# Norms tile by tile, an overlapped start of the experts, and PE masks in a two-layer diffusion step

### What is the reference?

```python
for l in range(DEPTH):                                   # 2
    hp, hs = modulate(xp, g_norm[l, 0], sh1p, sc1p), modulate(xs, g_norm[l, 0], sh1s, sc1s)
    mp, ms = even_mixer(...) if l % 2 == 0 else odd_mixer(...)   # in-projection, attention, out-projection
    xp, xs = xp + gt1p * mp, xs + gt1s * ms
    hp, hs = modulate(xp, g_norm[l, 1], sh2p, sc2p), modulate(xs, g_norm[l, 1], sh2s, sc2s)
    xp, xs = xp + gt2p * peer_ffn(hp, ...), xs + gt2s * peer_ffn(hs, ...)

def modulate(x, g, shift, scale):
    return rms_norm(x, g) * (1.0 + scale) + shift

def window_attn(...):                                    # per block of 128 queries, 8 heads
    s_loc = where(abs(qpos - kpos) <= D_WINDOW, q @ k_local * scale, NEG_INF)
    p = softmax(concat([s_loc, q @ k_ctx * scale, sink]))
    return p_local @ v_local + p_ctx @ v_ctx

def one(xb):                                             # peer_ffn
    s = einsum('thcd,hckd->thck', (xb @ wq).reshape(...), subkeys)
    s1, i1 = top_k(s[:, :, 0], 16); s2, i2 = top_k(s[:, :, 1], 16)
    top_s, pos = top_k(all pairwise sums of s1, s2, 16)
    idx, gate = the pairs' numbers at pos, softmax(top_s)
    act = gelu(einsum('thkd,td->thk', u_tab[idx], xb)) * gate
    return einsum('thk,thkd->td', act, v_tab[idx])
```

### What was edited?

Three parts. (1) Norms: sum, root, scaling, transposition and evacuation are done per tile. PE starts the first projection chunk on a tile when that tile is laid; in layer 1 the order of tiles is 2, 3, 4, 0, 1, and the adding of the experts' outputs to x is done per tile among them. The second norm runs within the last half of the output projection, and `route` starts on four tiles and turns the fifth after its first product. The output is stored tile by tile. (2) Tail of `route` and start of the experts: of the last head's lookup VectorE does the row half and GpSimd the column half; the gate's softmax is started ahead of that; all `h_nat` copies go to ScalarE; the splits of the first tables and five of eight `h_hi` parts are made before the routing matrix, in the gate's region and in free columns of hT; PE runs two groups of expert products before the first value product, and four products that opened the output banks are gone. The memset of the gather sums moves behind the first eight gathers. The columns of the adaLN loads are awaited by ScalarE as well. (3) Attention of layer 1: the masks are added by PE products with the identity into the scores' banks, ScalarE reads the scores from PSUM for the exponentials and copies the transposed probabilities, and VectorE scales each head's output as it evacuates it. Cut to its core:

```diff
 _, _, gmat, gathered, h_nat = views(0, KD * TD, 2 * GROUP * TD, RGROUP * TD, GATHERS * D, NS * D)
...
+gate_r = rounded("gate_r", [P, 5, TD], "gate", 0)
+h_lo = [hT_r[:, k, T0:T] for k in range(KD)]
+h_hi = [gate_r[:, k, :] for k in range(5)] + [hT_r[:, 2 * k:2 * k + 2, 0:TD // 2] for k in range(3)]
...
+    def turn_x(i):
+        pe.wait_ge(*me.due("xn_ready"))
...
+    def wait_laid(i):
+        pe.wait_ge(sem["d_free"], laid[i]["d_full"])
+        pe.wait_ge(sem["a_free"], laid[i]["a_full"])
...
+        turn_x(0)
+        turn_x(1)
...
-            for t in range(NT):
-                to_d = (n * NT + t) % 2 == 0 and n != 2
+            for i, t in enumerate(tiles_of(l) if n == 0 else range(NT)):
+                if n == 0:
+                    wait_laid(i)
...
                               start=(k == 0), stop=(k == KD - 1))
                 last.then_inc(sem["d_full" if to_d else "a_full"], 1)
...
+    def attend_two(keys_of, masks):
...
+        for r in range(2):
+            for i, (at, mask) in enumerate(masks):
+                last = mm(out[r][:, at:at + P], ident, mask, start=False, stop=True, skip_group_check=True)
+                if i + 1 == len(masks):
+                    last.then_inc(sem["s_full"], 1)
...
+            last.then_inc(sem["d_full"], 1)
+        scores(0)
+        scores(2)
+        turn(0)
+        for h in range(NH):
+            if h + 1 < NH:
+                turn(h + 1)
+            if h % 2 == 0 and h + 4 < NH:
+                scores(h + 4)
+            product(h)
+            if between:
+                between(h)
...
+                if n and t:
+                    turn_x(t - 1)
...
-        copied()
-        pe.wait_ge(sem["subk_in"], 16 * (l + 1))
+        for t in range(4):
+            wait_laid(t)
...
+                if g == 0 and at:
+                    turn_x(4)
+                    wait_laid(4)
...
-        def experts(b, n):
...
             pe.wait_ge(sem["u_split"], n)
             for j in range(GROUP):
                 pe.wait_ge(sem["gelu_done"], (n - 1) * GROUP + (j + 1))
+                out = pair[:, j, 0:TD]
                 for k in range(KD):
+                    if first and j == 0:
+                        pe.wait_ge(sem["h_split"], KD * l + k + 1)
                     for i, (u, h) in enumerate(((u_hi, h_hi), (u_hi, h_lo), (u_lo, h_hi))):
-                        last = mm(pair[:, j, 0:TD], R(u[b][:, P * (KD * j + k):P * (KD * j + k + 1)]), R(h[:, k, :]),
-                                  start=(k == 0 and i == 0), stop=(k == KD - 1 and i == 2))
+                        last = mm(like(out, k if h is h_hi else 0), R(u[b][:, P * (KD * j + k):P * (KD * j + k + 1)]),
+                                  R(h[k]), start=(k == 0 and i == 0), stop=(k == KD - 1 and i == 2))
...
         n0 = l * NG + 1
         pe.wait_ge(sem["g_free"], G_AHEAD + (l + 1) * TD // 4)
-        pe.wait_ge(sem["h_split"], KD * (l + 1))
-        experts(0, n0)
+        experts(0, n0, first=True)
+        experts(1, n0 + 1)
         copied()
-        for out in outs_at:
-            mm(out, const[0:1, C_SEL + P:C_SEL + 2 * P], const[0:1, 0:512], start=True, stop=False, skip_group_check=True)
-        with pe.Fori(0, NG // 2 - 1) as i:
-            experts(1, i * 2 + (n0 + 1))
-            values(0, i * 2 + n0)
...
+    def tile_sum(t):
+        act.wait_ge(*me.due("x_tile"))
+        give(do(junk, x[:, t, :], ACT.Square, accum_out=stat[:, t:t + 1]), "ss_ready")
+        root(1, t)
...
-                give(do(probs2[:, h % 2, 0:n], soft_s[:, h % 2, 0:n], ACT.Exp, bias=bias,
+                out = pair[:, (marks[("odd", qt)]["s_full"] + h) % 4, :]
+                give(do(probs2[:, h % 2, 0:n], out[:, 0:n], ACT.Exp, bias=bias, scale=WIN_SCALE,
                         accum_out=sums[:, h:h + 1]), "p_ready")
...
+            soften(0)
+            soften(1)
+            copy_a(pT2[:, 0, 0:n], n)
             for h in range(NH):
-                soften(h)
...
+                if h + 2 < NH:
+                    soften(h + 2)
+                if h + 1 < NH:
+                    copy_a(pT2[:, (h + 1) % 2, 0:n], n)
...
+    def leading(k):
+        do(R(h_hi[k]), like(hT[:, k, T0:T], k), ACT.Copy).then_inc(sem["h_led"], 1)
...
+            leading(k)
+        first_tables(l)
+        do(sinks[:, 0:1], vecs[:, S_SINK:S_SINK + 1], ACT.Exp)
         act.wait_ge(*me.due("gate_in"))
         give(do(fin_v, fin_v, ACT.Exp), "gate_exp")
...
     def routing_matrix(l):
...
         n0 = l * NG + 1
+        for k in range(5, KD):
+            leading(k)
         for b in range(2):
             act.wait_ge(sem[f"stage_out{b}"], 16 + 16 * (l + 1) * NB // 2)
-        for k in range(KD):
-            do(R(h_hi[:, k, :]), hT[:, k, T0:T], ACT.Copy).then_inc(sem["h_led"], 1)
...
+        sp.dma_start(a["y_prompt"] if t == 0 else a["y_sample"][P * (t - 1):P * t, :],
+                     x[:, t, :]).then_inc(sem["out_y"], 16)
+    sp.wait_ge(sem["out_y"], 16 * NT)
...
-            done = 6 * (l * NH + h)
             values = (steps[h % 2], top_i5[:, :, h, 1, :])
-            for w in range(2):
...
-        nc.gpsimd.memset(acc, 0.0).then_inc(sem["acc_zero"], 1)
...
+                if step == GATHERS:
+                    nc.gpsimd.memset(acc, 0.0).then_inc(sem["acc_zero"], 1)
...
+    def tile_root(t):
+        dve.wait_ge(*me.due("ss_ready"))
+        rstd(stat[:, t:t + 1], D)
...
+    def project(l, chunks, dst):
+        tiles = tiles_of(l)
+        def prepare(i):
+            if l:
+                for j in {0: (0, 1), 2: (2, 3), 3: (4,)}.get(i, ()):
+                    add_experts(l - 1, tiles[j])
+                tile_root(tiles[i])
+            scaled(i, tiles[i])
+        def first_chunk(i):
+            out = take_d()
+            give(V.tensor_copy(dst[:, tiles[i], 0:512], out[:, 0:512]), "d_free")
+        prepare(0)
+        prepare(1)
+        evac_norm(0, tiles[0])
+        evac_norm(0, tiles[1])
+        prepare(2)
+        first_chunk(0)
+        evac_norm(0, tiles[2])
+        prepare(3)
+        evac_norm(0, tiles[3])
+        prepare(4)
+        if l:
+            dve.sem_inc(sem["x_done"], 1)
+        first_chunk(2)
+        evac_norm(0, tiles[4])
+        first_chunk(4)
...
-                s_ = soft_s[:, h % 2, :]
-                for i, (at, w, m_at) in enumerate(parts):
-                    ins = stt(s_[:, at:at + w], out[:, at:at + w], WIN_SCALE, wmask[:, m_at:m_at + w],
-                              ALU.mult, ALU.add)
-                    if i + 1 < len(parts):
-                        link(ins)
-                give(ins, "s_free")
-                link(V.tensor_reduce(stat[:, 32 + h:33 + h], s_[:, 0:n], AX.X, ALU.max))
-                give(ts(stat[:, 32 + h:33 + h], stat[:, 32 + h:33 + h], sink[:, h:h + 1], -1.0,
-                        ALU.max, ALU.mult), "m_ready")
...
+                link(V.tensor_reduce(stat[:, 32 + h:33 + h], out[:, 0:n], AX.X, ALU.max))
+                give(ts(stat[:, 32 + h:33 + h], stat[:, 32 + h:33 + h], -WIN_SCALE, less_sink[:, h:h + 1],
+                        ALU.mult, ALU.min), "m_ready")
+            def summed(h):
+                dve.wait_ge(*me.due("p_ready"))
+                dve.wait_ge(*me.due("es_ready"))
+                signal("s_free")
+                link(tt(sums[:, h:h + 1], sums[:, h:h + 1], sinks[:, h:h + 1], ALU.add))
+                link(V.reciprocal(stat[:, 48 + h % 2:49 + h % 2], sums[:, h:h + 1]))
+            biggest(0)
+            biggest(1)
+            for h in range(NH):
+                if h + 2 < NH:
+                    biggest(h + 2)
+                summed(h)
+                out = take_d()
+                give(ts(att_o2[:, 64 * h:64 * h + 64], out[:, 0:64], stat[:, 48 + h % 2:49 + h % 2], None, ALU.mult),
+                     "d_free")
...
-                if n == 0 or t < NT - 1:
+                if n == 0:
                     link(ins)
-        give(ins, "x_done")
+                else:
+                    give(ins, "x_tile")
+                    if t:
+                        evac_norm(1, t - 1)
+                    tile_root(t)
+                    scaled(t, t)
+        dve.sem_inc(sem["x_done"], 1)
...
                 sixteen(lambda t: cand[:, t, :], lambda t: cand_cut[:, t, 0:NPAIR],
                         lambda t: fin_p3[:, t, h, :], lambda t: fin_v4[:, t, h, :])
                 places = fin_p3[:, :, h, :]
+                if h + 1 == NH:
+                    link(V.tensor_copy(sums40, fv3[:, :, 0]))
...
-        dve.wait_ge(sem["looked_up"], (l + 1) * NH)
-        fv3 = fin_v.rearrange("p (g k) -> p g k", k=TOPK)
-        link(V.tensor_copy(sums40, fv3[:, :, 0]))
-        give(tt(fv3, fv3, bc(sums40, TOPK, 2), ALU.subtract), "gate_in")
+                by_row = hot[h % 2][:, 0], bc(place, TOPK, 3), bc(bc(starts, TOPK, 1), NT, 1), ALU.is_ge
+                by_col = hot[h % 2][:, 1], bc(place2, TOPK, 3), bc(bc(iota[:, 0:TOPK], TOPK, 1), NT, 1), ALU.is_equal
+                if h + 1 < NH:
```

(81 more changed lines are left out.)

238 lines of the change are left out of this document (121 added, 117 removed).

### What does the profiler show before the change?

The page is one execution under the profiler, slowest core; times in us unless marked ns, Lnnn a source line. Parts: engine busy times, 40 slices in busy tenths (PEclk is TensorE's granted clock), DMA queues, the critical chain, the costliest instruction groups (busy, mean ns, idle before and its releaser), DMA issues.

```text
span 4159.9 us, 51278 instructions
## 1 busy us (share of the span) xinstructions
PE 3653.0 (88%) x17523; PEld 2878.2 (69%) x17523; DVE 3155.3 (76%) x5979; ACT 1214.8 (29%) x1818; POOL 1938.5 (47%) x1349
## 2 busy tenths in 40 slices
PE   6985578896889999999997956895889999999997
PEld 3454255443778998889986535453778998889986
DVE  1036554576979999999998167298979999999998
ACT  1031131111733333333332133100733333333332
POOL 0000000134657767777775000034657777778775
PEclk8987689898989999999999966997989999999999
DMA  5410001342679999999997100111679999999997
GB/s 203 166 43 7 0 1 41 115 159 82 181 267 399 398 403 396 401 401 396 403 396 302 74 33 1 51 41 41 180 271 397 401 399 397 400 400 398 399 398 302
DMA packets 318724, 1013.09 MB, mean 244 GB/s; under 512 B 23351, under 2 KB 121655, under 8 KB 296089
## 3 DMA queue, kind: packets, MB, share of 16 engines
q0 software_dynamic: 149936, 546.03, 33.7%
q1 hardware_dynamic: 166882, 440.55, 28.0%
q10 hardware_dynamic: 1800, 25.24, 1.6%
HBM read 958.16 MB, written 53.56 MB: 243 GB/s over the span
## 4 chain that ended last, share of the span: by engine, by line
PE 74%; DVE 13%; issue 6%; POOL 4%; ACT 2%; DMA 1%; POOLq 0%; DVEq 0%; ACTq 0%
PE pair L831 26%; PE bank L843 17%; PE pair L843 8%; PE bank L448 6%; PE bank L780 4%; POOL arena L1283 4%; PE bank L767 3%; PE bank L367 1%; PE pair L555 1%; PE bank L629 1%; DVE arena L1687 1%; PE bank L592 1%; DVE arena L1807 1%; DVE hT L1461 1%; DMA x<-in_x 1%
## 5 line engine op out<-in xcount | busy, mean ns | idle before, releaser
L1329 POOL DMA_INDIRECT arena<-in_peer_v,picked x512 | 834.2, 1629 | 238.7 <-issue 124.6
L1329 POOL DMA_INDIRECT arena<-in_peer_u_rows,picked x512 | 758.5, 1482 | 353.1 <-DVE dots L1923 225.6
L831 PE MATMUL pair<-h_hi,u_hi 128*128 128x384 f32 x2048 | 689.3, 337 | 30.9 <-issue 30.9
L831 PE MATMUL pair<-h_hi,u_lo 128*128 128x384 f32 x2048 | 687.5, 336 | 0.0
L831 PE MATMUL pair<-h_lo,u_hi 128*128 128x384 f32 x2048 | 687.4, 336 | 0.0
L1943 DVE SCALAR_TENSOR_TENSOR gate<-arena,act,gate 128x1024 f32<-128x1024 f32 x512 | 640.9, 1279 | 6.7 <-DVE act L1935 6.6
L1923 DVE CUSTOM_DVE_ANT_0 arena<-arena 128x1024 f32<-128x1024 f32 x512 | 612.4, 1219 | 15.1 <-DVE dots L1929 15.1
L831 PEld LDWEIGHTS pair<-h_hi,u_hi 128*128 128x128 f32 x2048 | 387.5, 189 | 39.6 <-issue 33.9
L1106 ACT ACTIVATE u_hi<-ring 128x2048 fp32r<-128x2048 f32 x128 | 245.4, 1919 | 522.9 <-DMA ring<-in_peer_u 522.9
L831 PEld LDWEIGHTS pair<-h_lo,u_hi 128*128 128x128 f32 x2048 | 387.2, 189 | 6.4
L831 PEld LDWEIGHTS pair<-h_hi,u_lo 128*128 128x128 f32 x2048 | 386.9, 189 | 0.0
(11 more groups left out here) (301 smaller groups left out, 5845.2 us busy)
## 6 DMA issues: line engine op xcount, KB each, us to landing
ring<-in_peer_u SPq DMA_DIRECT2D x128, 1024.0 KB, 8.0
ring<-in_peer_v SPq DMA_DIRECT2D x128, 1024.0 KB, 9.3
routing<-arena SPq DMA_DIRECT2D x24, 2048.0 KB, 8.7
arena<-routing SPq DMA_DIRECT2D x64, 768.0 KB, 9.9
ring<-in_w_ada SPq DMA_DIRECT2D x12, 2048.0 KB, 10.5
ring<-in_w_ada ACTq DMA_DIRECT2D x12, 2048.0 KB, 7.7
ring<-in_peer_wq SPq DMA_DIRECT2D x8, 2048.0 KB, 7.8
ring<-in_w_in SPq DMA_DIRECT2D x6, 2048.0 KB, 12.7
```

What stands on the lines that cost most here:

```text
L831: last = mm(pair[:, j, 0:TD], R(u[b][:, P * (KD * j + k):P * (KD * j + k + 1)]), R(h[:, k, :]), start=(k == 0 and i == 0), stop=(k == KD - ...
L1329: pool.indirect_dma_start(gathered[:, b, :], None, rows, bass.IndirectOffsetOnAxis(picked[:, n:n + 1], 0)).then_inc(sem[f"row_in{b}"], 16)
```

### How long did it take before?

| | |
|---|---|
| median of 3 runs | 4166.13 us (4164.41 to 4169.88) |
| profiled execution's own time | 4161.74 us |
| its span | 4159.9 us |
| busy: PE, VectorE (DVE), ScalarE (ACT), GpSimd (POOL) | 3653.0, 3155.3, 1214.8, 1938.5 us |
| chain that ended last, by engine | PE 74%, DVE 13%, issue 6%, POOL 4% |

### What was predicted before the run?

The experts hold PE without a gap and get no shorter, so gains come from stages around them where PE waits: terms sum to 128 us, 4166 to 4038, a few given back for reappearing waits, 4042 us, range 4012 to 4085.

### Faster or slower?

Change in run time: -3.2%.

The kernel after the change takes 4030.08 us (median of 4 runs, 4028.6 to 4030.66) against 4165.27 us before (4161.07 to 4169.88): a ratio of 0.9675, 95% interval 0.9658 to 0.9691. It is faster by 135 us, inside the range of 4012 to 4085 and 12 us under the predicted 4042.

What follows compares the result with a forecast made beforehand.

Steps and rivals of the forecast that it cites:

- the first norm and the last stores: At the first norm and the last stores of the output: 8 us fall away together.
- Second norm: Between output projection and route: by tile only the last tile's chain stays exposed, about 11 us per layer, 22.
- the way to slower: VectorE falls behind PE's earlier start in the experts, attention and output projection stretch: about 4185 us; slower 0.03.
- Route's tail: End of route, before the routing matrix: half the lookup and the softmax moved ahead give 11 us per layer, 22.
- Start of the experts: In the 20 us before the experts two groups of products now run: 16 us per layer, 32.
- Between the layers: In the 50 us between the layers VectorE's work stays but PE starts under it: 18 us.
- Attention: Layer 1's attention: two passes per head leave VectorE, about 7 us for each of four tiles, 26.

### Why was the prediction right in sum, and where its terms were off?

The change made the kernel faster by 135 us, from 4165.27 to 4030.08 us, and the prediction said 4042. The main cause is that PE waits less between the stages: its idle time fell from 506.9 to 393.0 us, which is 113.9 of the 131.0 us between the two profiled executions. Nearly the same products run, but the norms, the lookup's tail and above all the preparation of the experts lie beside PE's work or are gone. With the start of the experts put back (the high parts made late, the wait for all eight of them and the opening products) the kernel took 4070.0 us, 39.9 more; with the second norm put back whole 4053.63, 23.6 more; with layer 1's attention put back 4037.84, 7.8 more, of which noise may be a part; its own stage took 16.6 us more. The remaining parts (route's tail 19.2 us in both layers, the way from layer 0's first value product through the second projection 18.6, the first norm and the last stores 12.0 where 8 were predicted) were read from the starts of the stages in the two traces and not undone on their own. Another 5.0 us, in the building of the routing matrix, were not predicted and are not explained. That the sum came so close is partly luck: the start of the experts gave 12.3 us more than its term and the attention 12.1 us less.

**Second norm, predicted 22, measured 24.0: the size right, by other pieces.** The step was: PE is busy for half of the 21 us between output projection and route, and by tile only the last tile's chain stays exposed, so 11 us fall away in each layer. More fell away: in layer 0 the time from the last product of the output projection to route's first went from 23.2 to 4.0 us. But 3.4 us went back into the output projection, which now holds the transpositions, and 5.0 into route, which waits for the fifth tile after its first product. Layer 1 shows the same (18.9 us gained there, 2.6 and 3.2 given back). The sum had neither the larger gain nor what went back (a stretched output projection stood only in the way to slower), so the match of this term is in part luck.

**Route's tail, predicted 22, measured 19.2.** The step was: VectorE waits 10.45 us for GpSimd's lookup, and with half of the lookup and the softmax moved ahead about 11 us fall away in each layer. VectorE's wait fell from 10.45 to 0.17 us, and the tail by 9.7 and 9.5 us, as supposed.

**Start of the experts, predicted 32, measured 44.3: the mechanism only half right, the term mis-sized.** The prediction let two groups of products run in the gap and took 16 us for a layer. Only one group runs there: the second waits for the gelu of the first, and this for the store of the routing matrix. That early group is worth 7.5 to 8.4 us in a layer, shown by making the high parts late again. The other 14 us came from what the prediction hadn't priced: PE no longer waits for all eight parts (in the trace before it started 5.9 us after ScalarE began them; with the parts late but awaited one by one, 1.3 us), the four opening products are gone (5.7 us in the chain before), and the two groups run at a higher granted clock (the share of TensorE's full clock, 2.4 GHz, that the profile shows).

Before, PE had been idle for 15.5 us ahead of the first group, which began at a granted clock of 0.50, the half rate of 1.2 GHz, and ended at 1.00. The Trainium skill's page "TensorE: Matmul & The Clock Gate" (Part 1) says that the half rate is PE's default and that activity releases it; the trace agrees for this group. The second group began at 0.50 again, although PE had had no pause: the clock fell while PE ran the four opening products, which multiply a single row. Rows of the kernel before (us, busy time of PE, PE weight load, VectorE, ScalarE and GpSimd, then PE clock, DMA share, GB/s): the first group's two parts, then the start of the second group.

```profile
1180.94:1186.92 5.98, 5.98 (x19) 5.98 (x20) 2.11 (x1) 0.00 (x0) 4.76 (x5) 0.50 0.95 321
1187.00:1192.27 5.27, 5.27 (x32) 5.02 (x30) 0.56 (x1) 0.49 (x1) 0.61 (x1) 1.00 0.76 282
1197.20:1204.00 6.80, 6.80 (x20) 6.13 (x20) 5.27 (x7) 1.77 (x1) 2.23 (x2) 0.50 0.25 77
```

Both groups took 11.3 us, at 0.73 on average; after the change the second takes 8.6 us at 1.00. The clock fell this second time in both layers of the two kernels that have the opening products, and in one of the twelve starts of the experts of the six kernels that don't. So the opening products seem to have cost more than their own 5.7 us; why the clock fell under them is not shown.

**VectorE behind an earlier PE, the way to slower that was named, didn't come.** VectorE is at 988 of 1040 us in the experts, but in layer 0 its last row is added 0.6 us after the last value product ends, as before the change. From layer 0's first value product to layer 1's last projection product it took 1159.3 to 1159.7 us in the kernel after the change and in all six kernels with one part undone or left out, however late the experts had begun. So all of what the start gained in layer 0 is kept until the next layer.

**Between the layers, predicted 18, measured 18.6.** The step was: of 50 us PE is busy for 22, and its products can start under VectorE's work. From the last value product to layer 1's first projection product it is now 13.6 us instead of 35.1, and the projection takes 2.9 us longer, as supposed.

**Attention, predicted 26, measured 13.9: the term that came out at half its size.** The step was: VectorE bounds a query tile, so two passes per head taken from it make each of four tiles about 7 us shorter (four times 7 is 28; the sum has 26). For the kernel before the first half of this is right. In the chain of this stage, the work that at each moment the rest waited for, VectorE held 130.9 of 211.1 us and PE 53.2. What the step had too small is what the other engines take up. After the change VectorE holds 55.7 of 197.2 us, 75 less, but PE holds 98.6 and ScalarE 26.9, 45 and 18 more. The largest lines of the two chains, before and after, stand below as the view cuts them off (before, L1772 adds the mask, L1777 finds the maximum and L1687 copies the transposed probabilities; after, L588 makes the scores, L593 adds the masks, L613 multiplies with the values, L605 transposes):

```profile
by line: DVE arena L1772 10.3%; DVE stat L1777 9.6%; DVE arena L1687 9.3%; issue 8.3%; PE pair L565 5.4%; DVE arena L1701 4.7%; PE bank L716 4.3%; PE bank L592 4.1%; DVE stat L1778 3.8%; DVE stat L1697 2.7%; PE bank L699 2.6%; DVE arena L15
by line: PE pair L588 11.8%; PE pair L593 8.7%; PE bank L613 8.7%; issue 7.3%; PE bank L605 5.6%; PE bank L770 4.6%; DVE arena L1921 4.2%; ACT arena L1118 3.9%; DVE stat L1903 3.3%; ACT L1118 3.3%; PE bank L753 2.8%; ACT arena L970 2.7%; DV
```

VectorE's busy time fell by 46 us (144.9 to 99.4), but a query tile got only 1.7 to 4.2 us shorter (37.8 to 35.4 in the third). The chain now goes round: scores and masks on PE, maximum on VectorE, exponential on ScalarE, transposition on PE, copy on ScalarE, product on PE, with each engine waiting for another. The waits in the attention of the kernel after the change (us in total, times, longest) agree (L1903 and L1904 find the maximum, L1118 is the exponential, L1921 scales the output):

```profile
ACT arena L1118 <- DVE stat L1904: 37.8, 19, 4.5
...
PE bank L605 <- ACT arena L1118: 28.0, 16, 4.0
DVE arena L1921 <- PE bank L613: 27.8, 18, 2.8
DVE stat L1903 <- PE pair L593: 26.9, 8, 6.2
```

PE is busy for 131.9, VectorE for 99.4 and ScalarE for 84.7 of 197.2 us, none of them near full. With the mask products left out the attention got 6.9 us shorter, somewhat over half of the 12.1 us that are missing. They had held 17.2 us of the chain; but with them gone PE's granted clock fell from 0.71 to 0.65, and the products that stayed took longer (those with the values and the transpositions 9.4 us together). With the square root's table loads left out, 10.2 us of ScalarE's work, it got 2.5 us shorter. The Trainium skill's page "ScalarE: Activation LUTs" (What ACT_TABLE_LOAD costs) gives 1283 ns for a load and 2.66 us with the drain for a switch; the trace has 1.28 us for the load, with the next instruction 0.02 us behind it, so no drain of that size shows, and eight loads less gave a quarter of their own time. The rest of the missing gain is read from the chains and the waits, and no run isolated it.

**Layer 0's mixers, not in the sum, measured +6.0.** The edit leaves this stretch's instructions as they were, and in the six kernels with one part undone or left out the same code took 436.3 to 440.9 us. It goes with PE's granted clock, as the last section shows. All seven kernels with the change lie above the 434.8 us of the one trace before, so whether the change has a small part in it isn't shown.

### What carries over to other kernels?

Price a stage by its chain, and price what moves along with what goes: where several engines hand each head to one another, work taken from one returns only a part (75 us less of VectorE on the chain gave 13.9 us, since PE and ScalarE held 64 us more of it). Where one engine runs without a gap behind a gap, as PE did in layer 0's experts, whatever made it start earlier was kept in full. In such a gap look at each wait of the stage's first instructions by itself: a wait for all of eight parts, a few opening products and a start at a lower clock were worth more together (13.5 us when put back) than the early data (7.5 us).

### What did the runs show of the hardware?

A stretch with the same code and many short gaps on PE, layer 0's mixers, lasts differently from one kernel to another. The windows before and after the change:

```profile
251.00:685.80 434.80, 287.56 (x1509) 206.06 (x1507) 252.41 (x573) 114.27 (x225) 4.58 (x8) 0.77 0.03 12
```

```profile
244.10:684.90 440.80, 293.42 (x1508) 207.22 (x1507) 252.22 (x573) 114.22 (x225) 4.58 (x8) 0.76 0.03 11
```

VectorE's and ScalarE's busy times agree within 0.2 us; PE's is 5.9 us longer at a granted clock of 0.76 instead of 0.77, and the stretch 6.0 us. In the six kernels with one part undone or left out, which have the same code there, shifted by a few us, it took 436.3 to 440.9 us. With the granted clock worked out to three digits from the eight traces, the stretch goes with it: 434.8 us at 0.768, 436.3 to 437.4 at 0.758 to 0.762, and 439.7 to 440.9 at 0.755 to 0.756. What makes the clock differ isn't shown. A difference of 5 us in the whole time can thus come from a stretch that an edit doesn't touch, and small effects, like that of the masks, are better read from their own stretch than from the medians.
